# Order of the output projection in a hybrid attention block: eight token tiles between the last pair's steps, last pair's share by token halves

## The chip, the cores and the metric

One core of one Trainium2 chip. The metric is the device time of one execution in microseconds (us). All data is 32 bits wide. Matrix products run in the `fp32r` form: each operand is split into a high part and the low rest, and a product is made of three passes (high by high, high by low, low by high).

## What is computed

For 1024 tokens of width 1024, cut to what matters here:

```python
h = rms_norm(x, g_in)
qA, kA, vA, qB, kB, vB, qM, gate, qI, kI, wI = split(h @ w_in)
oA = dilated_mixture_attention(qA, kA, vA, slopes_a)      # 8 heads
oB = dsa_attention(qB, kB, vB, qI, kI, wI, slopes_b)      # 4 heads, top 256 keys, one key/value head
oM = memory_attention(qM, kM, vM)                         # 4 heads
o = concatenate([oA, oB, oM]) * silu(gate)
x = x + o @ w_out                                         # (1024 x 1024) @ (1024 x 1024)
return rms_norm(x, g_final)
```

The last two lines are what the change moves about.

## The kernel before, in words

Names: P = 128 (a tile of tokens or keys), HALF = 512, NP = 8 pairs of heads (in the order M, M, A, A, A, A, B, B; numbered 0 to 7), NT = 8 token tiles, STEPS = 64. Step s is pair s // 8, token tile s % 8. A tile i of an A or B pair looks at i + 1 key tiles (`key_tiles`). Its keys are worked on in one or two chunks of at most four tiles.

Each engine runs its own list in order, and semaphores tie the lists together. What a step s puts on each engine (loops over `range(STEPS + 1)`):

- TensorE: `scores(s)` (L1296: two banks `s_ps`), then for the step before `turn_prob(s-1, 0)` (L1371: transposes of the probabilities), a projection of w_in if one is planned (`fill`, L1260: 24 matmuls of 128x512 into `j_ps` or the lent bank `s_ps[0][:, 512:]`), `values(s-1, 0)` (L1395), and the same for the second chunk. A fill stands between a transpose and the values that wait for its copy; with two chunks it is cut in halves, one for each wait.
- VectorE: `add_bias(s, 0)`, `add_bias(s, 1)` (L1103 and the like: score plus distance table, row minimum), then `copy_probT(s-1, ...)` (L1112) which `values` waits for, after every fourth step `invert_sums` and `finish_group` (L1121 to L1134: the group's output times the gate), then the low parts of a query or key projection (`split_low`, L958), and at last low parts of output weights (L1175).
- ScalarE: the other half of the transposed copy (L813), two exponentials (L825), `evacuate` of the projection (L713 for a B query; L719 for a gate, with SiLU and its table load at L727 after the second half), then high parts of output weights (L849).
- GpSimd: low parts of the w_in tiles (`split_lo`, L578), the top-k masks (L612, L616), low parts of output weights with an even number (L624), and of the mixed tiles (L628, L633).
- SyncE issues every DMA, also in order.

`projection_of_step` sets where the projections stand. Pair 6 (steps 48 to 55) has its own gate at steps 50 and 51 and the query of pair 7 at steps 54 and 55.

The output projection. The gated outputs of pairs 0 to 6 are stored to DRAM in halves of the tokens (`store_mixed`) and read back by token tile (`load_mixed`, 448 KB); `mix_hi` (ScalarE, L797) and `mix_lo` (GpSimd, L628) split a tile, `last_hi` and `last_lo` do it for pair 7. The eight chunks of w_out (128 rows each) go to the columns of `h_hi` and `h_lo`, which are free once the last projection is done, so `wo_of_step` puts their splits at steps 56 to 59 (3, 2, 2, 1 chunks), through `WO_ROOMS` = 3 raw buffers. A unit (t, b) of `project_out` is token tile t by half b of the output columns: 8 pairs by 3 passes = 24 matmuls at L1442. `EARLY_OUT` lays seven units into steps 61 to 64:

```python
EARLY_OUT = {STEPS - 3: (None, (0, 0), None), STEPS - 2: ((0, 1), (1, 0), None),
             STEPS - 1: ((1, 1), (2, 0), None), STEPS: ((2, 1), (3, 0), (3, 1))}
```

The first place is before `values(s-1, 0)`, the second before the second chunk's values, the third at the end of the step. The other eight units (tiles 4 to 7, into `s_ps`) run after step 64. VectorE adds the residual to each unit (`add_residual`, L1142). ScalarE squares the finished rows (L866) and takes the root (L870), VectorE inverts it (`inverse_root`, L898 to L902) and multiplies by it and by g_final (`final_norm`, L1187): rows 0 to 3 together, then each of 4 to 7 alone. SyncE stores each row (L563).

## Time and profile before

| | us |
|---|---|
| median of 3 runs | 769.16 (765.81 to 771.03) |
| the profiled execution, its own time | 771.6 |
| its span, first to last instruction | 769.8 |

Times of the trace count from the start of the span. PE is TensorE, DVE is VectorE, ACT is ScalarE, POOL is GpSimd, SP is SyncE. `out<-in` names the tile written and a tile read. A bracket at the end of a row is the idle time of the engine before it and what ended it. A matmul's shown duration is longer than its share, since the next one starts before it is done. PEclk is the granted TensorE clock as a share of full speed. Steps can be told by L1296: `scores(48)` starts at 560.6, `scores(56)` at 622.1.

### The profile page before, as it was taken

The numbers are of one execution on the slowest core, as the hardware profiler recorded it, in microseconds if no ns is written. First come the engines' busy times: TensorE is split into PE (matmuls) and PEld (weight loads), VectorE is DVE, ScalarE is ACT, GpSimd is POOL, SyncE is SP. The second block draws the span as 40 slices with busy tenths as digits, with TensorE's granted clock in tenths as the row PEclk, the third lists the DMA queues.
The fourth block names the chain that finished last, engine by engine and source line by source line (L and its number), as shares of the span: only waits on it lengthen the run. The fifth ranks groups of instructions, "written<-read, shape, count | busy, mean of one in ns | idle before, by whom it ended". The sixth has DMA issues, their size and how long they took to land. (4 is left out here: it accounts for less than half of the span.)

```text
span 769.8 us, 11469 instructions
## 1 busy us (share of the span) xinstructions
PE 695.2 (90%) x4229; PEld 547.3 (71%) x4229; DVE 435.0 (57%) x1012; ACT 331.8 (43%) x633; POOL 131.4 (17%) x94
## 2 busy tenths in 40 slices
PE   2879999899999999899989998999978967899996
PEld 2667788666777777677767776777766755678884
DVE  4955775356565486547754885488633455332433
ACT  4666665343353344424442543355535346321411
POOL 1121001101220221131113111311140024011220
PEclk9999999999999999999999999999999996999999
DMA  8320002101101311211121112111110117204231
GB/s 311 87 56 27 28 28 82 28 1 41 42 28 42 97 55 42 82 42 29 42 83 43 28 42 83 42 29 42 28 69 15 29 41 231 88 13 159 103 120 55
DMA packets 53175, 48.76 MB, mean 63 GB/s; under 512 B 5744, under 2 KB 45696, under 8 KB 53120
## 3 DMA queue, kind: packets, MB, share of 16 engines
q1 hardware_dynamic: 53120, 48.02, 20.1%
q8 instruction: 35, 0.57, 0.3%
q14 instruction: 20, 0.16, 0.1%
HBM read 40.15 MB, written 7.86 MB: 62 GB/s over the span
## 5 line engine op out<-in xcount | busy, mean ns | idle before, releaser
L1260 PE MATMUL j_ps<-h_hi,w_hl 128*128 128x512 f32 (+2 forms) x624 | 205.2, 394 | 0.9 <-issue 0.9
L1260 PEld LDWEIGHTS j_ps<-h_hi,w_hl 128*128 128x128 f32 (+1 forms) x624 | 117.4, 189 | 24.9 <-issue 1.5
L578 POOL TENSOR_TENSOR w_hl<-w_raw,w_hl 128x1024 fp32r<-128x1024 f32 (+1 forms) x30 | 70.6, 2354 | 359.3 <-ACT w_hl L671 359.3
L1260 PE MATMUL j_ps<-h_lo,w_hl 128*128 128x512 f32 (+2 forms) x312 | 120.4, 386 | 0.0
L825 ACT ACTIVATE prob<-prob,nmax 128x256 f32<-128x256 f32 (+7 forms) x128 | 89.7, 703 | 50.7 <-DVE nmax L1103 44.3
L813 ACT ACTIVATE probT<-pt_ps 128x512 f32<-128x512 f32 (+3 forms) x88 | 41.3, 469 | 134.3 <-PE pt_ps L1371 133.7
L1260 PE MATMUL s_ps<-h_hi,w_hl 128*128 128x512 f32 x240 | 79.9, 402 | 1.1 <-POOL w_hl L578 1.1
L1371 PE MATMUL pt_ps<-ident,prob 128*128 128x128 f32 x496 | 76.5, 290 | 4.4 <-DVE gate L1130 3.8
L1371 PEld LDWEIGHTS pt_ps<-ident,prob 128*128 128x128 f32 x496 | 55.1, 145 | 25.9 <-issue 22.0
L1029 DVE TENSOR_SCALAR_CACHE_REDUCE picked<-idx,tk 128x384 f32<-128x384 f32 (+5 forms) x72 | 67.8, 942 | 1.4
L1260 PEld LDWEIGHTS j_ps<-h_lo,w_hl 128*128 128x128 f32 (+1 forms) x312 | 59.1, 189 | 10.8
L1112 DVE COPY probT<-pt_ps 128x512 f32<-128x512 f32 (+3 forms) x88 | 46.7, 530 | 32.3 <-PE pt_ps L1371 26.8
L1103 DVE CUSTOM_DVE_ANT_0 prob<-s_ps,bias 128x128 f32<-128x128 f32 (+7 forms) x64 | 45.9, 754 | 22.5 <-PE s_ps L1296 17.6
L1005 DVE SCALAR_TENSOR_TENSOR idx<-prob,w_i,idx 128x384 f32<-128x384 f32 (+5 forms) x42 | 40.2, 971 | 24.0 <-ACT prob L779 23.9
L1260 PEld LDWEIGHTS s_ps<-h_hi,w_hl 128*128 128x128 f32 x240 | 46.0, 191 | 10.6 <-issue 1.3
L1395 PE MATMUL o_ps<-probT,v_sb 128*64 128x128 f32 x576 | 42.0, 281 | 10.6 <-DVE probT L1112 10.6
L1395 PEld LDWEIGHTS o_ps<-probT,v_sb 128*64 128x64 f32 x576 | 30.7, 136 | 27.4 <-issue 26.3
L1260 PE MATMUL s_ps<-h_lo,w_hl 128*128 128x512 f32 x120 | 47.2, 393 | 0.0
L958 DVE SCALAR_TENSOR_TENSOR qk<-j_ps,qk 128x512 fp32r<-128x512 f32 (+2 forms) x25 | 15.6, 626 | 49.4 <-ACT qk L709 26.0
L1442 PE MATMUL j_ps<-h_hi,w_hl 128*128 128x512 f32 x128 | 41.6, 396 | 1.1 <-POOL w_hl L633 1.1
L1442 PE MATMUL s_ps<-h_hi,w_hl 128*128 128x512 f32 x128 | 39.6, 389 | 0.0
L1395 PE MATMUL o_ps<-probT,v_b 128*64 128x128 f32 x288 | 22.6, 294 | 17.1 <-DVE probT L1112 12.7
(213 smaller groups left out, 1074.3 us busy)
## 6 DMA issues: line engine op xcount, KB each, us to landing
w_raw<-in_w_in_dram SPq DMA_DIRECT2D x28, 512.0 KB, 3.6
bias<-in_a_tab_dram SPq DMA_DIRECT2D x8, 512.0 KB, 4.5
mixed_scratch<-gate SPq DMA_DIRECT2D x14, 256.0 KB, 2.4
bias<-mixed_scratch SPq DMA_DIRECT2D x8, 448.0 KB, 5.0
bias<-in_w_out_dram SPq DMA_DIRECT2D x6, 512.0 KB, 3.7
idx<-in_x_dram SPq DMA_DIRECT2D x4, 512.0 KB, 4.8
probT<-in_w_mem_kv_dram SPq DMA_DIRECT2D x4, 512.0 KB, 5.9
prob<-in_x_dram SPq DMA_DIRECT2D x4, 512.0 KB, 3.8
```

The lines of the kernel that those rows point to most:

```text
L578: pool.tensor_tensor(w_hl[:, w % 2, 1, :, 0:n], w_raw[:, :, 0:n], w_hl[:, w % 2, 0, :, 0:n].bitcast(F32), ALU.subtract).then_inc(w_lo_read ...
L813: act.activation(probT[:, g % 2, 0, 0:n, :], pt_ps[0][:, 0:n, :], ACT.Copy).then_inc(pt_ready[0], 1)
L825: act.activation(prob[:, a, s % 2, 0:n], prob[:, a, s % 2, 0:n], ACT.Exp, scale=-1.0, bias=nmax[:, a, s % 2:s % 2 + 1], accum_out=lsum[:, ...
L958: return dve.scalar_tensor_tensor(out=dst, in0=bank[rows, at:], scalar=scale, in1=hi.bitcast(F32), op0=ALU.mult, op1=ALU.subtract)
L1005: dve.scalar_tensor_tensor(out=x_slice(i), in0=relu[u % 4][:, 0:n], scalar=wt, in1=x_slice(i), op0=ALU.mult, op1=ALU.add).then_inc(idx_add ...
L1029: link(dve.tensor_scalar(some, xs, level, None, ALU.is_ge, ALU.add, accum_out=count))
L1103: dve.tensor_tensor_reduce(dst, s_ps[a][:, 0:n], table, scale, 3e38, ALU.add, ALU.min, low_out).then_inc(biased[a], 1)
L1112: dve.tensor_copy(probT[:, g % 2, 1, 0:n, :], pt_ps[1][:, 0:n, :]).then_inc(pt_ready[1], 1)
L1260: last = pe.matmul(bank[0:n, at:], a[:, k, 0:n], c[:, k, HALF * b + at:HALF * b + HALF], start=(k == 0 and q == 0), stop=(k == KD - 1 and ...
L1371: last = pe.transpose(pt_ps[a][:, n, :], prob[:, a, s % 2, P * k:P * k + P], ident[:, :])
L1395: last = pe.matmul(o_ps[DH * a:DH * a + DH, at], v, probT[:, g % 2, a, n, :], start=(k == 0), stop=(k == nk - 1))
L1442: last = pe.matmul(bank, a[:, p, :], c[:, p, cut], start=(p == 0 and q == 0), stop=(p == NP - 1 and q == 2))
```

## The change

- Pair 6 gets its four projections elsewhere: token half 0 of its gate at step 48, half 0 of pair 7's query at step 49, half 1 of the gate at step 51, half 1 of the query at step 53. The query of pair 7 goes to another place of `qk` (`Q_SLOT`).
- Output weights take the columns of `h_hi` and `h_lo` that each half of the last projection leaves: chunks 0 to 3 those of half 0, at steps 50, 51, 52, 53; chunks 4 and 5 at step 54, 6 and 7 at step 55. There are five raw buffers.
- Pairs 0 to 5 go through DRAM (384 KB for a tile). Pairs 6 and 7 are split on the chip by token halves: `part_hi` on ScalarE, `part_lo` on GpSimd, 128x512 each, at steps 53, 56, 60 and 64.
- Units run in the order of tiles 4, 5, 6, 7, 0, 1, 2, 3. Those of tiles 4 to 7 leave out pair 7 (21 matmuls) and stand in steps 56 to 60; those of tiles 0 to 3 (24 matmuls) in steps 60 to 64. Behind step 64 `project_last` makes pair 7's share of tiles 4 to 7, six matmuls each, and `add_last` adds it.
- The final norm: rows 0 to 3 are scaled by ScalarE (`scale_row`) and multiplied by g_final on GpSimd; rows 4 to 7 stay on VectorE, their roots in two groups of two. `inverse_root` has three `scalar_tensor_tensor` instead of four instructions behind the reciprocal. Several `tensor_tensor` of VectorE become `scalar_tensor_tensor`.

The core of the diff:

```diff
+ENDING = {0: (("gate", NP - 2), 0), 1: (("q", NP - 1), 0), 3: (("gate", NP - 2), 1), 5: (("q", NP - 1), 1)}
...
+    if p == NP - 2:
+        kind, b = ENDING.get(i, (None, None))
+        return (W_OF[kind], b) if kind else None
...
-WO_PER_STEP = [3, 2, 2, 1]
-WO_ROOMS = 3
+WO_AT = {STEPS - NT - 6: [0], STEPS - NT - 5: [1], STEPS - NT - 4: [2], STEPS - NT - 3: [3],
+         STEPS - NT - 2: [4, 5], STEPS - NT - 1: [6, 7]}
+WO_ROOM = [0, 1, 2, 3, 4, 0, 1, 2]
+MIXED_ROOM = [3, 2]
+
+OUT_TILES = [4, 5, 6, 7, 0, 1, 2, 3]
+LATE = [4, 5, 6, 7]
+
+FILL_OUT = {STEPS - 8: (None, None, (4, 0)),
+            STEPS - 7: ((4, 1), None, (5, 0)),
+            STEPS - 6: ((5, 1), None, (6, 0)),
+            STEPS - 5: ((6, 1), None, (7, 0)),
+            STEPS - 4: ((7, 1), None, (0, 0)),
+            STEPS - 3: ((0, 1), (1, 0), None),
+            STEPS - 2: ((1, 1), (2, 0), None),
+            STEPS - 1: ((2, 1), None, None),
+            STEPS: ((3, 0), None, (3, 1))}
+LENT_OUT = [(4, 0), (5, 0), (6, 0)]
+
+MIX_AT = {STEPS - NT - 1: [0], STEPS - NT: [1], STEPS - 7: [2], STEPS - 6: [3],
+          STEPS - 5: [4], STEPS - 4: [5], STEPS - 3: [6], STEPS - 2: [7]}
+
+PART_AT = {STEPS - NT - 3: (NP - 2, 0), STEPS - NT: (NP - 2, 1), STEPS - 4: (NP - 1, 0), STEPS: (NP - 1, 1)}
...
+        def wo_chunk(split, n):
+            at = HALF * (n // 4)
+            return split[:, 2 * (n % 4):2 * (n % 4) + 2, at:at + HALF]
...
         @block.sync
+                if at == 0:
                     load_wo(0)
                     load_wo(1)
+                if at == 1:
+                    load_wo(2)
+                    load_wo(3)
+                if at == 2:
+                    load_wo(4)
+                if at in (3, 4, 5):
+                    load_wo(at + 2)
+                if at == NT - 2:
+                    load_mixed(0)
+                if at == NT - 1:
+                    load_mixed(1)
+                    sp.dma_start(gf_row[:, :], g_final.unsqueeze(0).broadcast_to([P, D])).then_inc(gf_in, 16)
...
+                    for t in LATE[:3]:
+                        load_residual(t)
...
         @block.gpsimd
+            def part_lo(s):
+                p, g = PART_AT[s]
+                tokens = slice(HALF * g, HALF * g + HALF)
+                pool.wait_ge(part_hi_ready, PARTS.index((p, g)) + 1)
+                pool.tensor_tensor(qk[:, PART_SLOT[p] + 1, tokens], gates(p)[:, tokens],
+                                   qk[:, PART_SLOT[p], tokens].bitcast(F32), ALU.subtract).then_inc(part_lo_ready, 1)
...
+            part_lo(STEPS)
+            pool.wait_ge(gf_in, 16)
+            for t in range(4):
+                pool.wait_ge(y_scaled, t + 1)
+                pool.tensor_tensor(y_rows[t], y_rows[t], gf_row[:, :], ALU.mult).then_inc(y_final_pool, 1)
...
         @block.scalar
+            square_row(2)
+            square_row(3)
+            y_root(0, 0, 4)
...
+            act.wait_ge(y_inverse, 1)
+            scale_row(0)
+            square_row(4)
+            square_row(5)
+            y_root(1, 4, 6)
+            scale_row(1)
+            square_row(6)
+            scale_row(2)
+            square_row(7)
+            y_root(2, 6, 8)
+            scale_row(3)
...
         @block.vector
                 for n in [n for n in wo_of_step(s) if n % 2 == 1]:
                     dve.wait_ge(wo_hi_ready, n + 1)
-                    dve.tensor_tensor(wo_lo[:, n, :], wo_raw[n % WO_ROOMS],
-                                      wo_hi[:, n, :].bitcast(F32), ALU.subtract).then_inc(wo_lo_ready[1], 1)
+                    dve.scalar_tensor_tensor(out=wo_chunk(wo_lo, n), scalar=1.0,
+                                             in0=wo_raw[WO_ROOM[n]].rearrange("p (b c) -> p b c", b=2),
+                                             in1=wo_chunk(wo_hi, n).bitcast(F32), op0=ALU.mult,
+                                             op1=ALU.subtract).then_inc(wo_lo_ready[1], 1)
...
+            add_last(0)
+            start_norm(0, 0, 4)
+            dve.drain().then_inc(y_inverse, 1)
+            add_last(1)
+            add_last(2)
             dve.wait_ge(gf_in, 16)
+            start_norm(1, 4, 6)
+            final_norm(4)
+            add_last(3)
+            final_norm(5)
+            start_norm(2, 6, 8)
+            final_norm(6)
+            final_norm(7)
...
         @block.tensor
+            def project_last(n):
+                t = LATE[n]
+                if n == 0:
+                    pe.wait_ge(part_lo_ready, len(PARTS))
+                    for a in range(2):
+                        pe.wait_ge(biased[a], STEPS)
+                if n >= 2:
+                    pe.wait_ge(last_added, n - 1)
+                for b in range(2):
+                    for q, (a, c) in enumerate(parts_of(NP - 1, t, b)):
+                        last = pe.matmul(s_ps[n % 2][:, HALF * b:HALF * b + HALF], a, c, start=(q == 0), stop=(q == 2))
+                last.then_inc(out_done, 1)
```

## Rows read from the trace of the kernel before

**Rows 1.** The page, busy time by engine, and TensorE's clock in 40 slices.
```profile
PE 695.2 (90%) x4229; PEld 547.3 (71%) x4229; DVE 435.0 (57%) x1012; ACT 331.8 (43%) x633; POOL 131.4 (17%) x94
...
PEclk9999999999999999999999999999999996999999
```

**Rows 2.** TensorE by stretch: length, busy (instructions), clock, DMA share, GB/s.
```profile
560.60:622.10 61.50, 53.94 (x394) 0.94 0.11 35
622.10:659.60 37.50, 23.54 (x193) 0.82 0.56 184
659.60:718.60 59.00, 59.00 (x351) 1.00 0.21 65
```

**Rows 3.** The chain that ended last: start, us, engine, tile, line.
```profile
622.20 0.48 PE s_ps L1296 x6
...
668.14 5.49 PE j_ps L1442 x24
673.63 1.02 PE o_ps L1395 x16
...
681.30 1.60 PE s_ps L1296 x12
...
712.58 0.59 PE pt_ps L1417 x4
...
718.63 43.53 PE s_ps L1442 x192
```

**Rows 4.** TensorE in order of time: values that waited in steps 52 and 57.
```profile
591.85 1.09 PE L1395 MATMUL o_ps<-probT,v_b 128*64 128x128 f32 x16 [1.34 <-DVE probT L1112]
...
635.42 0.70 PE L1395 MATMUL o_ps<-probT,v_b 128*64 128x128 f32 x4 [4.03 <-DVE probT L1112]
```

**Rows 5.** VectorE in order of time, steps 54 to 58.
```profile
602.72 1.09 DVE L1103 CUSTOM_DVE_ANT_0 prob<-s_ps,idx 128x896 f32<-128x896 f32 x1 [3.41 <-PE s_ps L1296]
...
612.10 1.39 DVE L958 SCALAR_TENSOR_TENSOR qk<-j_ps,qk 64x512 fp32r<-64x512 f32 x2 [3.56 <-ACT qk L713]
...
624.08 0.29 DVE L1103 CUSTOM_DVE_ANT_0 prob<-s_ps,dist 128x128 f32<-128x128 f32 x1
...
631.46 2.98 DVE L1175 TENSOR_TENSOR h_lo<-bias,h_hi 128x1024 fp32r<-128x1024 f32 x1
...
636.88 1.23 DVE L1175 TENSOR_TENSOR h_lo<-bias,h_hi 128x1024 fp32r<-128x1024 f32 x1 [1.56 <-ACT h_hi L849]
```

**Rows 6.** ScalarE in order of time, gate's evacuation, a query's, weight splits.
```profile
588.16 1.28 ACT L727 ACT_TABLE_LOAD   x1
589.45 1.06 ACT L727 ACTIVATE gate<-gate 128x1024 f32<-128x1024 f32 x1
...
610.87 1.19 ACT L713 ACTIVATE qk<-j_ps 64x512 fp32r<-64x512 f32 x2 [2.59 <-PE j_ps L1260]
...
627.55 2.00 ACT L849 ACTIVATE h_hi<-bias 128x1024 fp32r<-128x1024 f32 x2
```

**Rows 7.** GpSimd and VectorE at the same moments, in order of time.
```profile
369.38 2.43 DVE L1032 SCALAR_TENSOR_TENSOR tk<-tk,rungs 128x1 f32<-128x1 f32 x1
369.43 2.37 POOL L578 TENSOR_TENSOR w_hl<-w_raw,w_hl 128x1024 fp32r<-128x1024 f32 x1 [14.33 <-ACT w_hl L671]
...
713.93 2.13 POOL L628 TENSOR_TENSOR w_hl<-bias,w_hl 128x896 fp32r<-128x896 f32 x1 [12.89 <-ACT w_hl L797]
713.99 0.69 DVE L1134 TENSOR_TENSOR v_sb<-o_ps,v_sb 128x512 f32<-128x512 f32 x1
```

**Rows 8.** ScalarE at the first root; the end of the chain.
```profile
723.42 1.28 ACT L870 ACT_TABLE_LOAD   x1
...
762.91 1.16 ACT qk L866 x2
765.49 1.28 DVE prob L1187
```

**Rows 9.** The page, DMA issues: KB each, median us to landing.
```profile
bias<-mixed_scratch SPq DMA_DIRECT2D x8, 448.0 KB, 5.0
```

More of the change, by code:

```diff
@@ L551, in _ @@
[L551 to L562 removed]
+                    load_residual(at - NT - 4)
@@ L708, in evacuate @@
                     elif what == "q" and PAIRS[p][0] == "A":
-                        last = act.activation(qk[:, 0, cut], bank[:, :], ACT.Copy, scale=query_scale(p, 0))
+                        last = act.activation(qk[:, Q_SLOT[p], cut], bank[:, :], ACT.Copy, scale=query_scale(p, 0))
                     elif what == "q":
@@ L712, in evacuate @@
                             rows = slice(DH * a, DH * a + DH)
-                            last = act.activation(qk[rows, 0, cut], bank[rows, :], ACT.Copy, scale=query_scale(p, a))
+                            last = act.activation(qk[rows, Q_SLOT[p], cut], bank[rows, :], ACT.Copy,
+                                                  scale=query_scale(p, a))
                     else:
@@ L872, in _ @@
-            for t in range(NT):
-                if t + 4 < EARLY + 2 or t >= EARLY and t + 2 < NT:
-                    ahead = t + 4 if t < EARLY else t + 2
-                    mix_hi(ahead)
-                    last_hi(ahead)
-                square_row(t)
-                if t >= EARLY - 1:
-                    y_root(t - EARLY + 1, 0 if t < EARLY else t, t + 1)
+                        act.wait_ge(wo_in[WO_ROOM[n]], 16 * (len(rooms_before(n)) + 1))
+                        act.wait_ge(j_done, use_number["w", N_W - 1, n // 4] + 1)
@@ new lines, in _ @@
+                        act.activation(wo_chunk(wo_hi, n), wo_raw[WO_ROOM[n]].rearrange("p (b c) -> p b c", b=2),
+                                       ACT.Copy).then_inc(wo_hi_ready, 1)
+                if s in MIX_AT and s <= STEPS - NT:
+                    act.wait_ge(j_done, projected(N_W - 1))
+                for n in MIX_AT.get(s, []):
+                    mix_hi(n)
+                if s in PART_AT:
+                    part_hi(s)
+                if STEPS - 2 <= s < STEPS:
+                    square_row(s - STEPS + 2)
@@ L921, in square_sum @@
                                               ALU.mult, ALU.add, stat[:, 0, r:r + 1]))
-                link(dve.tensor_tensor(stat[:, 0, r:r + 1], stat[:, 0, r:r + 1], partial, ALU.add))
+                link(dve.scalar_tensor_tensor(out=stat[:, 0, r:r + 1], in0=stat[:, 0, r:r + 1], scalar=1.0, in1=partial,
+                                              op0=ALU.mult, op1=ALU.add))
             chains = [0]
@@ L973, in split_low @@
                 else:
-                    part(qk[lower, 1, cut], lower, qk[lower, 0, cut], query_scale(p, 0))
-                    last = part(qk[upper, 1, cut], upper, qk[upper, 0, cut], query_scale(p, 1))
+                    hi, lo = qk[:, Q_SLOT[p], cut], qk[:, Q_SLOT[p] + 1, cut]
+                    part(lo[lower, :], lower, hi[lower, :], query_scale(p, 0))
+                    last = part(lo[upper, :], upper, hi[upper, :], query_scale(p, 1))
                 last.then_inc(j_split, 1)
@@ L1054, in choose @@
                     link(dve.tensor_scalar(cut8[:, 1, :], eight[:, :], extra, NEVER, ALU.is_ge, ALU.mult))
-                    link(dve.tensor_tensor(cut8[:, 2, :], cut8[:, 0, :], cut8[:, 1, :], ALU.add))
+                    link(dve.scalar_tensor_tensor(out=cut8[:, 2, :], in0=cut8[:, 0, :], scalar=1.0, in1=cut8[:, 1, :],
+                                                  op0=ALU.mult, op1=ALU.add))
                 elif slot == HALVINGS + 4:
@@ L1440, in project_out @@
-                for p in range(NP):
+                for p in range(NP - 2):
                     for q, (a, c) in enumerate(passes):
-                        last = pe.matmul(bank, a[:, p, :], c[:, p, cut],
-                                         start=(p == 0 and q == 0), stop=(p == NP - 1 and q == 2))
+                        pe.matmul(bank, a[:, p, :], wo_half(c, p, b), start=(p == 0 and q == 0), stop=False)
+                pairs = [NP - 2] + ([] if t in LATE else [NP - 1])
+                for p in pairs:
+                    pe.wait_ge(part_lo_ready, PARTS.index((p, t // 4)) + 1)
+                    for q, (a, c) in enumerate(parts_of(p, t, b)):
+                        last = pe.matmul(bank, a, c, start=False, stop=(p == pairs[-1] and q == 2))
@@ L1476, in _ @@
             assert m == len(uses)
-            for t in range(EARLY, NT):
-                for b in range(2):
-                    project_out(t, b)
+            for n in range(len(LATE)):
+                project_last(n)
 def distance_table():
```

288 lines of the change are left out of this document (145 added, 143 removed).

## The prediction

> **What bounds the kernel now.** I read the page first. TensorE is busy 90% of the span and its clock is full but for one slice [rows 1], so time is to be had only where it waits or runs at half clock, and behind its last matmul. Then TensorE by stretch, from `scores(48)` on [rows 2]: in pair 6 it is busy 53.9 of 61.5 us, from `scores(56)` to the first unit only 23.5 of 37.5 at a mean clock of 0.82, and from there on all the time at full clock. So the hole that units could fill lies in steps 56 to 60. The waits in it are values waiting for VectorE's copy: 1.34 us in a plain step, 4.03 where a low part of output weights stands ahead of it in VectorE's list [rows 4].
>
> Next the chain, for full-clock costs [rows 3]. A matmul of 128x512 costs 43.53/192 = 0.227 us, so 24 are 5.45 and 21 are 4.76. Values of four key tiles take 1.02, and transposing them as much (0.51 us for each key tile in all). Scores go from 0.48 (one tile) to 1.60 (eight), 8.3 for a pair's eight steps; turning the sums is 0.59.
>
> TensorE's work from 560.6 to the end of unit (3, 1), at 718.6: scores 16.5, transposes and values of steps 47 to 63 (80 key tiles) 41.0, five turns of sums 3.0, four projections and eight units 65.4: 125.9 of 158.0 us. **Lost: 32.1 us**, 11.8 of them in pair 6 and 20.3 behind it. Behind unit (3, 1) come 43.5 us of matmuls and 7.6 to the end of the span: 51.2.
>
> **The frame of the sum.** The change removes no matmul. By the end of (3, 1) it has made all units but the 24 matmuls of `project_last`: 81.6 us instead of 43.6, so the work ahead of that point is 163.9. Span after = 560.6 + 163.9 + L + R, with L the time lost ahead of it and R the rest. Before, L is 32.1 and R 51.2 with 38.0 less work.
>
> **Steps 57 to 64: the holes go.** Now a unit of 4.76 or 5.45 stands before the values of each step and mostly behind them too, and covers bias, exponentials and copies. I followed the other lists: each `mix_hi` waits for the unit two tiles back and, with `mix_lo` (1.8 us, from 2.13 for 896 columns [rows 7]), is ready three or more us ahead; tile loads (5.0 us [rows 9]) have a tile's two units, 10 us, for themselves; the residuals and g_final, issued as soon as the weights are split, have the time of step 56. The halves of pair 7 need 3.4 us from turned sums (two gate products 1.4, high part 0.6, low part 1.2, latencies) and have 4.8. Left are about 0.1 where (7, 0) follows (6, 1) into one bank, 0.8 and 0.9 at the second chunks of steps 63 and 64, and 1.0 of small change (53.0 measured against 52.5 summed from 665.6 to 718.6): **2.8 us**.
>
> **Steps 48 to 56: they come back in pair 6.** All eight weight splits now lie in pair 6, whose four projections cover four steps as before, but others. ScalarE needs 1.0 us for a chunk [rows 6], VectorE 1.23, GpSimd 2.37 [rows 5, 7]. Adding the bias costs VectorE 1.01 a head for seven key tiles and 0.21 for one (in pitch, from durations of 1.09 and 0.29 [rows 5]), so 0.13 more with each tile. Values start two of these, a copy (0.6) and 0.15 after VectorE is free or the scores are there.
> - Steps 48, 49: the fills cover the values, but the sums' bank (0.3) and the new query tile's low part on GpSimd stay: 1.1 us.
> - Step 50 (no fill): VectorE first splits the query of step 49, 1.19 + 1.39 after its fill [rows 5, 6]; then two biases. Values wait 2.6.
> - Step 52 (no fill): step 51 gives ScalarE the gate's second half: copy 0.6, table load 1.28, SiLU 1.06 [rows 6], then the high part of chunk 1, 1.0; VectorE's low part of chunk 1 waits for it and stands ahead of the bias of step 52. The bias starts 5.4 us after the fill instead of 2.1; values wait 1.34 + 3.3 = 4.7 [rows 4].
> - Step 54 (no fill): query evacuation 1.2, VectorE's split 1.4 and its chunk 3 (1.23), then biases 2.0 and copy: values wait 4.1, the second chunk's 0.6.
> - Step 55 (no fill): chunks 4 and 5. ScalarE 2.0; GpSimd's chunk 4 (2.37) runs when VectorE's chunk 5 arrives, and VectorE waits it out, as its 2.98 instead of 1.23 shows [rows 5]. Biases 2.3. Values wait 4.5 and 0.8.
> - Step 56: chunks 6 and 7 in the same way, small biases: 3.5 and 0.9.
>
> Sum 22.8. The edits themselves cost TensorE nothing; each wait is a hole with nothing to lay in it, since units can't start before the weights are whole. What is queued behind the late bias is the copy and all of the next step.
>
> **Clock.** Holes of 1.5 to 4 us before were followed by half clock (0.5 of full is 1.2 GHz): 0.06 and 0.18 missing from the mean of the first two stretches [rows 2] is 7 and 13 us at half clock. Holes as large as those of steps 52 to 56 should bring some 25 us of it. Half of a stretch is lost only where TensorE holds the chain up, not under the biases: by my count 0.8 behind step 50, 1.7 behind 52, 1.3 and 1.3 in 54 and 55, 2 to 3 in 56 and the first unit. I take **7**; bounds 2 (as little as pair 6 has now) and 12 (all 25 us).
>
> L = 2.8 + 22.8 + 7 = **32.6**, against 32.1. What pair 7 gains, pair 6 gives back.
>
> **The rest, R**, counted from the end of (3, 1). Add 0.7 and square 1.16 [rows 8] to 1.95; the root's table load 1.28 [rows 8] to 3.25; root and inverse to 4.35 (before, root and inverse took 1.4 in all, from 764.07 to 765.49; one small step less is 1.2). Meanwhile the first `project_last` and its add. ScalarE scales row 0 (1.0), squares rows 4 and 5 (1.15 each) to 7.7; root and inverse bring VectorE to 8.95. From there VectorE has four final products of 1.2 pitch [rows 8] and the last inverse (0.6), GpSimd three products of 2.37 (128x1024 [rows 7]). If they can't overlap they end 4.9 + 0.6 + 7.1 = 12.6 later, at 21.5. The last product ends 3.0 before the end of the span now (765.49 + 1.28 against 769.8). **R = 24.5**, though only 1.4 us of matmuls a tile are left: the row work that lay under 43.5 us of matmuls now lies behind them.
>
> Can they overlap? A VectorE instruction on one element a lane took 2.43 us, exactly as long as GpSimd's product beside it, while one with an operand in PSUM kept its 0.69 beside another [rows 7]. The final products and the inverse steps take both operands from SBUF, so I count them one after the other; turning `tensor_tensor` into `scalar_tensor_tensor` doesn't help, since the 2.43 was one. The Trainium skill says the same (SBUF — State Buffer, "Who interferes with whom": with two SBUF inputs beside a reading GpSimd the later one blocks for the whole instruction), and speaks against giving rows to GpSimd here. Without any such block the chain runs through ScalarE: scale, square, scale to 11.3, last add, square at 12.6, inverse 13.8, two products 16.3, and GpSimd's last row at 16.4, with 3.4 for a store queued behind two others: R = 19.8. These are the two bounds, with 26 where an unlucky order leaves a gap.
>
> **Sum.** 560.6 + 163.9 + 32.6 + 24.5 = 781.6 us of span, 11.8 more. Its own time is 1.8 above the span, and the profiled execution lies 2.4 above the median of the runs, so the median becomes **781**. It breaks even with L = 20.8.
>
> **Rivals.**
> - *Within 1% (761.5 to 776.9, about what a measurement can tell from no change).* Clock 2 and no block in the tail: L = 27.6, R = 19.8, span 771.9, time **771**. For it: after 657 holes of 1.6 us didn't lower the clock. Against: the 4 us holes of steps 52 to 55, and [rows 7].
> - *Faster: pair 6 loses no more than now.* One mechanism: the weight splits of steps 51 to 55 end before VectorE would start the next bias, as a chunk of 1.23 could if ScalarE reached its high part early. Then L = 11.8 + 2.8 and R = 19.8: span 758.9, **758**. It decides at L below 13 with that tail, that is where the six long waits shrink by half. For it: ScalarE and VectorE are each busy under half the span [rows 1], and the holes of pair 7 surely go. Against: in step 57 just this order gave 4.03 [rows 4], and in both lists the split stands ahead of what `values` needs.
> - *The change doesn't fill pair 7*, because rows, residuals or mixed tiles arrive late: each late tile adds up to 5, the time goes to 785 and beyond. The slack above speaks against it; it is the upper end.
>
> **Chances.** Forecast with the late-tile case 0.58, within 1% 0.26, faster 0.16. The range takes in the same case whole and most of the faster one, and above it clock 12 with a tail of 26: 760 to 788.
>
> **What the profile will show.** Right: values of steps 52, 54 and 55 that wait over 3.5 us for VectorE's copy, with the low part of a chunk ahead of it; clock near 0.75 between `scores(54)` and the first unit, which ends 80 to 90 us after `scores(48)`; TensorE busy without a hole in steps 57 to 62; unit (3, 1) ending near 757; 20 to 26 us from there to the end, and inverse steps or final products of VectorE stretched beside GpSimd's. Wrong: the first unit ended before 635 (the splits were hidden), or a last row stored under 20 us after (3, 1), or holes in steps 57 to 61 with a releaser that is a DMA or a mixed tile.

## The result, and the profile after

The changed kernel takes **782.38 us** (median of 4 runs, 780.33 to 785.29) against 768.66 for the kernel before on the same chip (the three runs of above and a fourth): ratio 1.018, interval 1.0145 to 1.0211. It is slower by almost 14 us, and its profiled execution has a span of 780.8 us where the sum gave 781.6.

I read the page of the changed kernel first, in the same three lines as [rows 1]:

```profile
PE 695.7 (89%) x4229; PEld 546.2 (70%) x4229; DVE 437.3 (56%) x993; ACT 334.8 (43%) x631; POOL 144.7 (19%) x94
...
PEclk9999999999999999999999999999999789999996
```

The work is the same: 4229 matmuls, 695.7 us busy after 695.2. So the 11 us of span are not work but waits, clock and an end in which TensorE has nothing to do. The clock row shows a dip of two slices ahead of the last stretch at full clock, where before there was one, and a last slice at 6 where there was a 9.

Then TensorE by stretch, the answer to [rows 2]. The cuts are `scores(48)`, the end of the first unit, the end of unit (3, 1) and the end of the span; columns are length, busy time of TensorE, of its weight loads, VectorE, ScalarE and GpSimd, granted clock, DMA share and GB/s:

```profile
560.21:646.73 86.52, 68.03 (x475) 52.54 (x473) 36.88 (x72) 39.33 (x73) 25.87 (x11) 0.90 0.26 90
646.73:754.73 108.00, 106.38 (x630) 84.07 (x631) 31.25 (x64) 26.74 (x54) 13.66 (x8) 1.00 0.14 43
754.73:780.80 26.07, 5.96 (x24) 3.98 (x22) 17.85 (x24) 11.69 (x18) 12.05 (x4) 0.72 0.40 161
```

The middle row is what the change was for: 106.4 of 108.0 us busy at full clock, the holes of the last pair are gone. The first row has the idle time that took their place, 18.5 us. The last row is the end: 26.1 us, of which TensorE works 6.0, where before 43.5 of the last 51.2 were matmuls.

The waits of the first row, from TensorE in order of time, beside [rows 4]:

```profile
582.94 0.66 PE L1509 MATMUL o_ps<-probT,v_b 128*64 128x128 f32 x8 [2.53 <-DVE probT L1207]
...
598.23 1.40 PE L1509 MATMUL o_ps<-probT,v_b 128*64 128x128 f32 x16 [4.44 <-DVE probT L1207]
...
617.40 1.98 PE L1509 MATMUL o_ps<-probT,v_b 128*64 128x128 f32 x16 [3.98 <-DVE probT L1207]
...
628.18 1.09 PE L1509 MATMUL o_ps<-probT,v_b 128*64 128x128 f32 x16 [1.56 <-DVE probT L1207]
...
635.92 1.54 PE L1509 MATMUL o_ps<-probT,v_b 128*64 128x128 f32 x16 [2.73 <-DVE probT L1207]
```

These are the first values of steps 50, 52, 54, 55 and 56. I follow the largest wait, 4.44, backward through two engines. ScalarE and VectorE in order of time, beside [rows 6] and [rows 5]:

```profile
591.44 1.28 ACT L805 ACT_TABLE_LOAD   x1
592.73 1.06 ACT L805 ACTIVATE gate<-gate 128x1024 f32<-128x1024 f32 x1
593.70 1.04 ACT L943 ACTIVATE h_hi<-bias 128x1024 fp32r<-128x1024 f32 x1
```

```profile
594.77 1.23 DVE L1276 SCALAR_TENSOR_TENSOR h_lo<-bias,h_hi 128x1024 fp32r<-128x1024 f32 x1 [8.46 <-ACT h_hi L943]
595.91 0.82 DVE L1198 CUSTOM_DVE_ANT_0 prob<-s_ps,idx 128x640 f32<-128x640 f32 x1
```

VectorE has stood still for 8.46 us, since the high part comes behind the gate's table load and SiLU; the bias of step 52, whose scores had ended at 592.8, starts only at 595.91, and the values wait for it.

Two later chunks, 5 on VectorE and 4 on GpSimd, show the two engines beside each other, as in [rows 5] and [rows 7]:

```profile
622.34 2.55 DVE L1276 SCALAR_TENSOR_TENSOR h_lo<-bias,h_hi 128x1024 fp32r<-128x1024 f32 x1 [1.45 <-ACT h_hi L943]
```

```profile
621.44 2.37 POOL L708 TENSOR_TENSOR h_lo<-w_raw,h_hi 128x1024 fp32r<-128x1024 f32 x1 [5.80 <-ACT h_hi L943]
```

The same instruction that takes 1.23 alone takes 2.55, and it ends at 624.89, 1.1 us after GpSimd's (623.81), as if it had got under way only then.

And the end, VectorE and then GpSimd (beside [rows 8]):

```profile
766.11 2.25 DVE L1291 SCALAR_TENSOR_TENSOR bias<-bias,stat,gf_row 128x1024 f32<-128x1024 f32 x1
768.27 2.30 DVE L986 TENSOR_SCALAR stat<-stat 128x2 f32<-128x2 f32 x1
...
771.63 1.28 DVE L1291 SCALAR_TENSOR_TENSOR w_raw<-w_raw,stat,gf_row 128x1024 f32<-128x1024 f32 x1
772.83 3.36 DVE L1291 SCALAR_TENSOR_TENSOR dist<-dist,stat,gf_row 128x1024 f32<-128x1024 f32 x1
```

```profile
760.30 2.38 POOL L719 TENSOR_TENSOR gate<-gate,gf_row 128x1024 f32<-128x1024 f32 x1 [7.53 <-ACT gate L960]
764.07 6.48 POOL L719 TENSOR_TENSOR idx<-idx,gf_row 128x1024 f32<-128x1024 f32 x2 [1.38 <-ACT idx L960]
771.92 3.19 POOL L719 TENSOR_TENSOR idx<-idx,gf_row 128x1024 f32<-128x1024 f32 x1 [1.38 <-ACT idx L960]
```

Three of VectorE's instructions are stretched: 2.25 and 3.36 instead of 1.28, and a step on two numbers a lane, 2.30 instead of 0.17. Together 5.2 us. GpSimd is stretched too: two products that would take 4.7 take 6.48, and the last takes 3.19 instead of 2.37.

Below, D is the time from `scores(48)` to the end of unit (3, 1), R the rest of the span, T their sum; in the kernel before T is 209.2, in the changed one D is 194.5, R 26.1 and T 220.6. T leaves out the 560 us ahead, which no edit touches and which end between 556.6 and 561.6 in the profiled executions. D, R and T come from one execution each, while each time below is a median, and executions of one kernel differ by several us; so a price read from D, R or T is a price in the profile.

### The profile page after: what moved, and what is told of

It reads as the page before. It is cut to its first block and busy times, and to the rows that moved or that the text cites. A ratio compares the mean times of both kernels' runs of the same rounds, so it can differ in the third digit from the quotient of the medians.

```text
span 780.8 us, 11455 instructions
## 1 busy us (share of the span) xinstructions
PE 695.7 (89%) x4229; PEld 546.2 (70%) x4229; DVE 437.3 (56%) x993; ACT 334.8 (43%) x631; POOL 144.7 (19%) x94
## 5 line engine op out<-in xcount | busy, mean ns | idle before, releaser
L1371 PE MATMUL s_ps<-h_hi,w_hl 128*128 128x512 f32 x240 | 79.7, 400 | 1.0 <-POOL w_hl L649 1.0
L1207 DVE COPY probT<-pt_ps 128x512 f32<-128x512 f32 (+3 forms) x88 | 46.7, 530 | 36.1 <-PE pt_ps L1485 30.6
L1560 PE MATMUL j_ps<-h_hi,w_hl 128*128 128x512 f32 x156 | 51.6, 399 | 0.0
L1509 PEld LDWEIGHTS o_ps<-probT,v_sb 128*64 128x64 f32 x576 | 30.6, 136 | 25.2 <-issue 25.2
L1371 PE MATMUL o_ps<-h_hi,w_hl 128*128 128x512 f32 (+1 forms) x96 | 33.9, 392 | 2.8 <-POOL w_hl L649 2.8
```

What stands on the lines that cost most here:

```text
L1207: dve.tensor_copy(probT[:, g % 2, 1, 0:n, :], pt_ps[1][:, 0:n, :]).then_inc(pt_ready[1], 1)
L1371: last = pe.matmul(bank[0:n, at:], a[:, k, 0:n], c[:, k, HALF * b + at:HALF * b + HALF], start=(k == 0 and q == 0), stop=(k == KD - 1 and ...
L1509: last = pe.matmul(o_ps[DH * a:DH * a + DH, at], v, probT[:, g % 2, a, n, :], start=(k == 0), stop=(k == nk - 1))
L1560: pe.matmul(bank, a[:, p, :], wo_half(c, p, b), start=(p == 0 and q == 0), stop=False)
```

## The experiments

My theory had four parts: waits behind VectorE's low parts, half clock behind the waits, VectorE and GpSimd shutting each other out at the end, and row work bared at the end. The rival for each was that the loss sits elsewhere and the edit moves nothing. Every ratio is to the kernel before as it was timed beside that experiment: 767.26 us for e1 to e4, 769.71 for e5 to e8 (another chip), 769.02 for e9 to e11.

**e1: all low parts of output weights on GpSimd.**

```diff
-                for n in [n for n in wo_of_step(s) if n % 2 == 0]:
+                for n in wo_of_step(s):
                     pool.wait_ge(wo_hi_ready, n + 1)
...
-                for n in [n for n in wo_of_step(s) if n % 2 == 1]:
-                    dve.wait_ge(wo_hi_ready, n + 1)
-                    dve.scalar_tensor_tensor(out=wo_chunk(wo_lo, n), scalar=1.0,
...
```

> The changed kernel with all eight low parts of the output weights on GpSimd, none on VectorE. Theory 1 (on record: in steps 52 to 56 the values wait because a low part stands ahead of the bias in VectorE's list): the wait in step 52 falls from 4.4 us to about 3.2 (the high part still delays ScalarE's half of the copy), in step 54 from 4.0 to 2.8, in step 55 VectorE's 2.55 goes and in step 56 the wait falls from 2.7 to about 1; the first unit (4, 0) ends 4 to 6 us earlier than 646.7, the whole takes about 777 us. GpSimd has 2.37 us a chunk and is idle there; it becomes late only if its last chunk ends behind the sums of step 56. Theory 2 (the low parts are off the path, the holes come from half clock and the missing projections): waits stay within 0.5 us of what they were, time within 2 us of 782.

775.36 us against 767.26: 1.0114 (1.0067 to 1.016), D 190.6, R 26.0. Two of the long waits shrank, from 4.44 and 3.98 (and that of step 56 from 2.73 to 0.88):

```profile
593.25 1.09 PE L1503 MATMUL o_ps<-probT,v_b 128*64 128x128 f32 x16 [1.48 <-ACT probT L907]
...
610.87 1.43 PE L1503 MATMUL o_ps<-probT,v_b 128*64 128x128 f32 x16 [2.73 <-DVE probT L1207]
```

The releaser of the first is now ScalarE: in its list the copy still stands behind the gate and the high part. What is left in step 54 stands, in VectorE's list, behind the query's split, which no run here moves. The wait of step 52 fell further than the 3.2 expected, but a new one of 1.14 opened behind it, for VectorE's copy of the inverted sums. The moved low part runs on GpSimd at that moment, and the copy takes 2.32 instead of the 0.43 it has there in the changed kernel:

```profile
593.10 2.32 DVE L1217 COPY linv<-lsum 128x512 f32<-128x512 f32 x1
```

```profile
592.79 2.36 POOL L708 TENSOR_TENSOR h_lo<-bias,h_hi 128x1024 fp32r<-128x1024 f32 x1 [9.67 <-ACT h_hi L943]
```

So VectorE's low parts cost 4 us of D. TensorE's idle time in D fell only from 20.1 to 15.6, so most of the holes have another cause, and the time at half clock did not fall at all: 17 us in both profiles.

**e2: the end without GpSimd's products** (it leaves out the product with g_final for rows 0 to 3, and stores them when they are scaled).

```diff
-            pool.wait_ge(gf_in, 16)
-            for t in range(4):
-                pool.wait_ge(y_scaled, t + 1)
-                pool.tensor_tensor(y_rows[t], y_rows[t], gf_row[:, :], ALU.mult).then_inc(y_final_pool, 1)
...
-                    sp.wait_ge(y_final_pool, t + 1)
+                    sp.wait_ge(y_scaled, t + 1)
```

> The changed kernel without the product by g_final for rows 0 to 3 (left out; these rows are stored as ScalarE scaled them), so GpSimd does nothing behind the last part. Theory 1 (the final products of VectorE and GpSimd block each other): VectorE's stretched instructions (2.25, 2.30 and 3.36 us where 1.28, 0.17 and 1.28 are their own length) go back to these, 5.2 us in all, and the time from the end of unit (3, 1) to the end of the span falls from 26.1 to about 21, the whole to about 777 us. Theory 2 (the tail is bound by ScalarE's squares and scalings): 25 us or more stay.

777.8 us, 1.0158 (1.0097 to 1.0219), which the time alone doesn't tell from the changed kernel's 1.018. The profile does: D is 194.8 as it was, R 20.1 instead of 26.1. VectorE's stretched lines are back at their own length:

```profile
764.37 1.28 DVE L1287 SCALAR_TENSOR_TENSOR bias<-bias,stat,gf_row 128x1024 f32<-128x1024 f32 x1
765.67 0.17 DVE L982 TENSOR_SCALAR stat<-stat 128x2 f32<-128x2 f32 x1
...
768.10 1.28 DVE L1287 SCALAR_TENSOR_TENSOR dist<-dist,stat,gf_row 128x1024 f32<-128x1024 f32 x1
```

So in the profile three products of 2.4 us on an engine that was otherwise free cost 6 us in all: 5.1 up to the end of VectorE's last product, which is the stretching, and 0.9 in the stores behind it. What remains of R, 20, is row work that GpSimd doesn't disturb.

**e3: unread matmuls in the holes.** 8, 14, 14, 12 and 10 matmuls of 512 columns into a bank that nothing reads then, ahead of the first values of steps 50, 52, 54, 55 and 56.

```diff
+IDLE_MMS = {50: 8, 52: 14, 54: 14, 55: 12, 56: 10}
...
+                if s in IDLE_MMS:
+                    wait_evacuated(pe, m - 1)
+                    for _ in range(IDLE_MMS[s]):
+                        pe.matmul(j_ps[:, :], kk_b[:, 0, 0:P], kk_b[:, 0, 0:HALF], start=True, stop=True)
                 if s >= 1:
                     values(s - 1, 0)
```

> The changed kernel with matmuls whose result nobody reads laid into the holes before the first values of steps 50, 52, 54, 55 and 56 (8, 14, 14, 12 and 10 of 128x512, 0.227 us each at full clock). It tells what the half clock costs. Theory 1 (7 us on record; the trace shows 17 us at half clock between 599 and 640, in which TensorE's own instructions are stretched by some 5 to 6 us): the clock stays full from 575 on and unit (4, 0) ends 3 to 5 us earlier in spite of 13 us more matmuls; the whole about 778 us. Theory 2 (the holes are set by VectorE and ScalarE alone, the clock costs nothing): the same 782, or up to 3 us more where a hole is smaller than what was laid in.

777.43 us, 1.0144 (1.0099 to 1.0189), with 58 matmuls more. The interval reaches up to the changed kernel's ratio, but its four times (777.04 to 778.32) all lie below that kernel's four (780.33 to 785.29). TensorE from `scores(48)` to the end of (3, 1), first the changed kernel and then this one:

```profile
560.21:754.73 194.52, 174.42 (x1103) 136.61 (x1102) 68.13 (x136) 66.07 (x127) 39.53 (x19) 0.96 0.19 64
```

```profile
558.30:749.20 190.90, 181.54 (x1161) 142.24 (x1160) 67.99 (x135) 66.39 (x127) 39.61 (x19) 1.00 0.20 66
```

The granted clock is 1.00 instead of 0.96. 58 unread matmuls at 0.227 are 13.2 us, so the kernel's own matmuls took 168.3 instead of 174.4: **half clock costs TensorE 6.1 us in the changed kernel**. Of them 3.6 arrive in D. The holes take back the other 2.5: idle time and fillers together are 22.6 us, the idle time before was 20.1. Only in step 50 is it the fillers, which outlast their hole by 0.6. Most of it is step 55, first in the changed kernel and then in this one:

```profile
622.09 2.93 PE L1407 MATMUL s_ps<-kk_b,qk 64*128 64x512 f32 x12
624.94 1.67 PE L1485 MATMUL pt_ps<-ident,prob 128*128 128x128 f32 x8
```

```profile
617.47 1.66 PE L1408 MATMUL s_ps<-kk_b,qk 64*128 64x512 f32 x12
619.06 1.09 PE L1486 MATMUL pt_ps<-ident,prob 128*128 128x128 f32 x8
...
624.00 1.09 PE L1510 MATMUL o_ps<-probT,v_b 128*64 128x128 f32 x16 [1.08 <-DVE probT L1208]
```

At full clock scores and transposes are done sooner, but the values still wait for VectorE's copy, so the hole is 3.85 us (620.15 to 624.00) instead of 1.56. From the start of the scores to the values it is 6.1 us at half clock and 6.5 at full: half clock cost the path nothing there.

**e4: step 51's high part ahead of the gate.**

```diff
-                    if projection_of_step(s):
+                    if projection_of_step(s) and s != 51:
                         evacuate(m)
                         m += 1
                     for n in wo_of_step(s):
...
+                    if s == 51:
+                        evacuate(m)
+                        m += 1
```

> The changed kernel with one edit: in step 51 ScalarE takes the high part of chunk 1 before it evacuates the gate (copy, table load, SiLU). Theory 1 (the wait of 4.4 us in step 52 is the chain gate, table, SiLU, high part, low part, bias): the wait falls to about 1.3 us, the half clock behind it goes, unit (4, 0) ends 3 to 5 us earlier, the whole about 778 us. Theory 2 (the wait is the table load and SiLU alone, as 1.34 us before): it falls by less than 1 us.

A miss by time: 780.67 us, 1.0192 (1.0145 to 1.024), not told from the changed kernel. In the profile the wait did what was asked of it, 4.44 to 1.33, but the time at half clock, which should have gone with it, is 17 us as before:

```profile
593.95 1.09 PE L1512 MATMUL o_ps<-probT,v_b 128*64 128x128 f32 x16 [1.33 <-DVE probT L1210]
```

D was 190.4 there. But that execution took 775.72 us and the other three 780.15 to 782.95, so their median shows no gain. The cause of the wait is shown, its price in time isn't.

**e5: the end put in another order.** Unit (3, 0) at the end of step 64, then the four `project_last`, and (3, 1) last; rows 4 to 7 are normed as one group before row 3, GpSimd takes rows 0 to 2 only.

```diff
-            STEPS: ((3, 0), None, (3, 1))}
+            STEPS: (None, None, (3, 0))}
...
             for n in range(len(LATE)):
                 project_last(n)
+            project_out(3, 1)
...
+                if s == STEPS:
+                    start_norm(0, 0, 3, 3)
+                    dve.drain().then_inc(y_inverse, 1)
...
-            add_last(0)
-            start_norm(0, 0, 4)
-            dve.drain().then_inc(y_inverse, 1)
-            add_last(1)
-            add_last(2)
+            for n in range(4):
+                add_last(n)
             dve.wait_ge(gf_in, 16)
-            start_norm(1, 4, 6)
+            start_norm(1, 4, 8, 7)
             final_norm(4)
-            add_last(3)
+            add_out(3, 1)
             final_norm(5)
-            start_norm(2, 6, 8)
+            start_norm(2, 3, 4, 8)
+            final_norm(3)
             final_norm(6)
             final_norm(7)
```

> The changed kernel with another order behind step 64: unit (3, 0) at the end of the step, then the four last projections of tiles 4 to 7, then unit (3, 1); rows 0 to 2 are normed as one group while TensorE still works, rows 4 to 7 as a second, row 3 alone at the end; GpSimd has the products of rows 0 to 2 only. Theory 1 (26.1 us lie behind the last long unit because the row work of all eight rows starts there): now only two unnormed rows' worth of latency and about five products of VectorE stand behind (3, 1), some 10 us instead of 26; 0.9 us is lost where (3, 0) no longer covers the first values of step 64. Time about 767 us. Theory 2 (the row work is so much that wherever it starts, it ends at the same time: VectorE has about 18 us of adds, inverses and products from the end of (3, 0) on): the tail behind (3, 1) stays over 18 us and the time over 775.

775.52 us against 769.71, 1.0076 (1.0041 to 1.011). R fell from 26.1 to 10.0, but D rose from 194.5 to 201.1: my 767 had forgotten that the four `project_last`, 24 matmuls and 5.4 us, move ahead of the point from which R is counted. T is 211.1, a gain of 9.5, though this execution, 771.2, lies 4.3 below its kernel's median; by the ratios, 1.0076 after 1.018, the gain is 1.0%. VectorE's last lines show why R is short: GpSimd is done by then, nothing is stretched, and only one small group of steps stands between the products.

```profile
761.29 0.15 DVE L988 TENSOR_SCALAR stat<-stat 128x1 f32<-128x1 f32 x1
...
762.49 1.28 DVE L1296 SCALAR_TENSOR_TENSOR idx<-idx,stat,gf_row 128x1024 f32<-128x1024 f32 x1
...
764.89 1.28 DVE L1296 SCALAR_TENSOR_TENSOR dist<-dist,stat,gf_row 128x1024 f32<-128x1024 f32 x1
```

**e6: e5 with e1 and e4.** Its diff is the three above.

> e5 with the edits of e1 (low parts of the output weights on GpSimd) and e4 (high part of chunk 1 before the gate) added. e1 and e4 each took about 4 us from the stretch between scores(48) and the end of (3, 1), partly the same half clock behind step 52. Theory 1: together 5 to 7 us, so about 760 us, under the kernel before. Theory 2 (they remove the same microseconds, those of step 52): 4 us, 763 us.

766.15 us, 0.9942 (0.9909 to 0.9974): a little faster than the kernel before. The median is 9.4 us below e5's, more than either theory gave. The profile shows less of it: T is 208.3, D 198.2. The waits of steps 52, 54 and 56 are 1.34, 2.73 and 0.88, yet D is only 2.9 below e5's. The clock took the rest: in this profile 24 us are at half clock (580 to 587 and 620.5 to 638.5), in e5's and the changed kernel's 17. This execution, 768.3, lies 2.2 above its median and e5's 4.3 below, so the two profiles show less than the gain, and how much of the clock's share belongs to the kernel and how much to the execution stays open.

**e7: e6 with unread matmuls** (8, 2, 6, 5 and 2 in steps 50, 52, 54, 55 and 56, cut to what is left of the holes).

> e6 with matmuls whose result nobody reads in the holes that are left (8, 2, 6, 5 and 2 in steps 50, 52, 54, 55 and 56). e3 had full clock throughout with 58 of them and was 3.6 us shorter up to the end of (3, 1). Theory 1 (half clock still stretches the path in steps 54 to 56): 2 to 3 us less than e6. Theory 2 (too few of them keep the clock up, or what they save they cost): within 1 us of e6.

**760.42 us (758.85 to 761.54), 0.9881 (0.9837 to 0.9925): the fastest of all, faster than both kernels.** Against e6 it gains 5.7 us, twice what was expected. TensorE up to its last matmul, in e6 and in e7:

```profile
558.25:756.47 198.22, 182.81 (x1126) 143.23 (x1124) 69.78 (x146) 75.69 (x141) 54.20 (x26) 0.94 0.21 71
```

```profile
558.05:748.70 190.65, 179.56 (x1149) 139.73 (x1147) 70.11 (x146) 75.60 (x141) 54.48 (x26) 1.00 0.22 74
```

23 instructions more, 7.6 us less. 23 times 0.227 is 5.2, so the kernel's own matmuls took 174.3 instead of 182.8: 8.5 us were clock, against an execution of e6 that lies above its median.

**e8: the kernel before with all low parts on GpSimd.** Is the mending of e1 just as good without the change?

```diff
-                for n in [n for n in wo_of_step(s) if n % 2 == 0]:
+                for n in wo_of_step(s):
                     pool.wait_ge(wo_hi_ready, n + 1)
...
-                for n in [n for n in wo_of_step(s) if n % 2 == 1]:
-                    dve.wait_ge(wo_hi_ready, n + 1)
-                    dve.tensor_tensor(wo_lo[:, n, :], wo_raw[n % WO_ROOMS],
...
```

> The kernel before, with the low parts of its eight chunks of output weights all on GpSimd. It asks whether the hole of step 57 was the same mechanism. Theory 1: the wait of 4.03 us in step 57 falls to about 1.2, those of steps 59 and 60 by 1 us, half clock from 633 to 643 mostly goes; GpSimd is done with its eighth chunk (8 times 2.37 from 628.7) by 650, before the first unit at 659. The first unit starts 4 to 8 us earlier, time 762 to 765 us. Theory 2 (other waits take its place: the mixed tiles' split by GpSimd comes later and the first unit waits for it): within 2 us of 768.

No: 769.62 against 769.71, 1.0026 (0.9995 to 1.0057). The 4.03 of [rows 4] is 1.11, but a hole of 5.10 opened a step later, for ScalarE's copy:

```profile
636.18 1.12 PE L1391 MATMUL o_ps<-probT,v_b 128*64 128x128 f32 x8 [5.10 <-ACT probT L813]
```

ScalarE in order of time says what it stood for:

```profile
633.10 1.06 ACT L849 ACTIVATE h_hi<-bias 128x1024 fp32r<-128x1024 f32 x1 [3.28 <-DMA bias<-in_w_out_dram]
634.80 1.06 ACT L849 ACTIVATE h_hi<-bias 128x1024 fp32r<-128x1024 f32 x1 [0.65 <-DMA bias<-in_w_out_dram]
635.76 0.37 ACT L813 ACTIVATE probT<-pt_ps 128x256 f32<-128x256 f32 x1
```

With three rooms the next raw chunk can be loaded only when a low part has freed one, and the high part waits in ScalarE's list ahead of the copy.

**e9: e8 with five rooms in the kernel before.**

```diff
-WO_ROOMS = 3
+WO_ROOMS = 5
...
-        wo_raw = [bias[:, 0, :], bias[:, 1, :], w_raw[:, :, :].rearrange("p k m -> p (k m)")]
+        wo_raw = [bias[:, 0, :], bias[:, 1, :], w_raw[:, :, :].rearrange("p k m -> p (k m)"),
+                  v_sb[:, 1, :, :].rearrange("p t f -> p (t f)"), picked[:, :]]
...
```

> The kernel before with five rooms for raw output weights (v_sb[:, 1] and picked added, all five loaded at step 56) and all low parts on GpSimd; nothing else moved. Theory 1 (with three rooms GpSimd's row of low parts frees them late, ScalarE's next high part waits for its load and the copies of the transposed probabilities stand behind it): the waits of 5.10 and 1.80 us for ScalarE's copies in steps 58 and 59 fall to some 1.1 each, the 4.03 of step 57 is 1.1 as in the run with GpSimd alone, and the half clock around 634 to 648 shrinks; 765 to 767 us. Theory 2 (ScalarE and GpSimd are late for another reason, GpSimd's 19 us of low parts themselves): the waits stay and the time is 769 to 770.

767.95 against 769.02, 0.9979 (0.995 to 1.0007). The two waits fell as the first theory said, to 0.61 and 0.74, and T to 207.6, but a wait of 2.23 came in step 61. Here as in e11 ScalarE now stands for the mixed tiles, which go into the rooms `bias`; their loads are issued when GpSimd has split the last chunks that lie there. The time is just above the 765 to 767 expected and isn't told from no change.

**e10: the kernel before with unread matmuls** (6, 14, 5, 5, 8 and 6 in steps 56 to 61), **and e11: with e9's edits too** (and 4 instead of 14 in step 57, whose hole is smaller there).

```diff
+IDLE_MMS = {56: 6, 57: 14, 58: 5, 59: 5, 60: 8, 61: 6}
...
+                if s in IDLE_MMS:
+                    wait_evacuated(pe, len(uses) - 1)
+                    for _ in range(IDLE_MMS[s]):
+                        pe.matmul(j_ps[:, :], kk_b[:, 0, 0:P], kk_b[:, 0, 0:HALF], start=True, stop=True)
```

> The kernel before, with 6, 14, 5, 5, 8 and 6 unread matmuls of 512 columns (kk_b by kk_b into j_ps) ahead of the first values of steps 56 to 61, nothing else changed. Theory 1 (holes cost twice, once as idle time and once as half clock behind them): the 13.6 us at half clock from 633.3 to 643.5 and 650.3 to 653.7 run at full clock, 6.8 us less of clock, from which any unread matmul that outlasts its hole is taken: 763 to 766 us. Theory 2 (the half clock here is the price of waits that no filler mends, since the fillers wait in order too): 769 to 771.

> Both edits on the kernel before: five rooms and all low parts on GpSimd, and 6, 4, 5, 5, 8 and 6 unread matmuls in steps 56 to 61. It says what the order of the kernel before is worth once its holes and its clock are mended, beside 760.42 us for the changed kernel with its tail, its low parts and its clock mended. Theory 1 (the two gains add, 3 us of holes and 5 of clock): 761 to 763 us, so that moving units between the steps is worth at most 1 to 2 us of its own. Theory 2 (the interleaved order carries a gain of its own): 765 us or more.

e10: 769.4, 0.9995 (0.997 to 1.0021). e11: 770.49, 1.0008 (0.9982 to 1.0034). By time the second theory holds in both, by mechanism only half of it does. TensorE up to its last matmul, in the kernel before and in e10:

```profile
560.60:762.15 201.55, 180.03 (x1126) 141.88 (x1124) 80.22 (x166) 73.46 (x144) 38.30 (x23) 0.95 0.25 86
```

```profile
561.58:760.66 199.08, 184.60 (x1170) 145.78 (x1168) 80.29 (x166) 73.50 (x144) 38.42 (x23) 0.99 0.26 87
```

The clock did rise. The 44 fillers are 10.0 us, so the kernel's own matmuls took 174.6 instead of 180.0; but fillers and idle time are 24.5 us, where the idle time was 21.5. So 3.0 of 5.4 us of clock are lost again, and as in e3 little of it to fillers that are too long (0.4 in step 56). In steps 58 and 59 the values still wait for VectorE behind the fillers:

```profile
639.73 0.66 PE L1396 MATMUL o_ps<-probT,v_b 128*64 128x128 f32 x8 [1.22 <-DVE probT L1113]
...
644.74 0.88 PE L1396 MATMUL o_ps<-probT,v_b 128*64 128x128 f32 x12 [1.50 <-DVE probT L1113]
```

From the end of the transposes these two holes are 2.4 and 2.7 us, where they were 1.15 and 1.05: VectorE sets the pace there, and what TensorE does faster it waits for. The 2.5 us that are left in the profile the medians don't show. In e11 the price moved on: its longest wait is in step 61, 3.21, and ScalarE's list names the cause:

```profile
646.44 0.95 ACT L804 ACTIVATE w_hl<-bias 128x896 fp32r<-128x896 f32 x1 [4.42 <-DMA bias<-mixed_scratch]
```

So the change does carry a gain of its own: e7 has 760.42 (ratio 0.9881) against 769.4 and 770.49 (0.9995 and 1.0008) for the old order with its waits and its clock mended as far as these edits go, T 200.7 against 206.7 and 206.9. Its matmuls are as many; 174.3 and 174.6 us of them stand beside 16.4 us of idle time and fillers in e7 and 24.5 in e10. The 8 us of difference are less idle time, and they lie in the last pair: up to `scores(56)` idle time and fillers are 11.3 us in e7 and 7.6 in e10, behind it 5.0 and 16.9. That is the interleaved units, together with what came with them (five rooms, parts split on the chip); no run takes these apart. The end is not in this sum: from the last matmul on e7 takes 10.0 us and e10 7.6.

## Why the prediction was right, point by point

**The frame held.** 560.6 + 163.9 + L + R was 781.6. In the profile 560.2 + 163.9 + 30.6 + 26.1 is 780.8. L missed by 2.0 us one way and R by 1.6 the other, and inside L the waits missed by 4.3 and the clock by 1.4 the other way: that the sum is off by only 0.8 is luck.

**The last pair: right.** The holes are gone; behind the first unit 3.7 us are lost where I had 2.8.

**Pair 6: right in kind, 4 us too large.** The waits sum to 18.5, not 22.8. Steps 50, 52 and 54 came out as worked: 2.53, 4.44 and 3.98 for 2.6, 4.7 and 4.1. The term that was mis-sized is step 55: 1.56 instead of 4.5. I had charged the wait and the clock in full and separately, but `scores(55)` and the transposes behind it ran at half clock (2.93 and 1.67 us, in e3 1.66 and 1.09) while VectorE caught up. With the clock held, in e3, that hole is 3.85: 2.3 us of the miss are half clock that had already filled it, 0.6 are a hole priced too high. Step 56, 2.73 for 3.5, is only priced too high: it is 2.74 in e3 too. What e1 and e4 add: step 52 has two holders of one hole, VectorE's low part and ScalarE's gate ahead of the high part; with either mended the wait falls to 1.5 or 1.3, and with both, in e6, to 1.34 and no further.

**Clock: 7 forecast, 6.1 by e3.** The profile has 17 us at half clock up to the first unit, not 25. Beside the waits (18.5) and the stretch behind the first unit (3.7) L holds 8.4 us more; e3 puts a direct price of 6.1 on the clock, and the other 2.3 no run takes apart. Of the 6.1 the kernel would get back 3.6, as e3's D shows, since some of the half clock lies beside VectorE's work. The granted clock between `scores(54)` and the first unit was 0.81, not near 0.75. In this sum the rival's clock of 2 us is too little; as a price on the path, 3.6 is nearer to its 2 than to my 7.

**The end: 24.5 forecast, 26.1 measured.** That VectorE and GpSimd would take turns was right, and e2 shows it by its absence: R 20.1, near the lower bound of 19.8 worked out for no block (e2 leaves the products out altogether, where that bound had them beside VectorE's). That is also what the Trainium skill says (SBUF — State Buffer, "Who interferes with whom"), and the rows of the final products agree: 2.25 and 3.36 instead of 1.28. What I had not sized is where the block falls. It took the one small step between two chains, the variance of the last rows (2.30 instead of 0.17), on which root, inverse and both last products wait, and the last product of all (3.36). The inverse steps that I named were not hit. The small step reads one tile and not two, so what I took from the Trainium skill doesn't cover it. Up to the end of VectorE's last product the sum was right, 21.5 us after (3, 1) in both, but by luck: it counted three products of GpSimd in full, 7.1 us, where the profile has 5.2 of stretching (GpSimd's first product was over before VectorE's first began), and it left out the last add between the products, 1.1, and the small steps around it. The 1.6 us that are missing lie behind the last product: 4.6 us to the end of the span where I took 3.0 from the kernel before; three rows are stored there within 1.1 us.

**The rivals.** *Within 1%* needed two small terms and got neither. *Faster* had the right place: with the splits mended, the clock held and another order at the end, e7 has 760.42, where this rival gave 758. It decides at the holes of pair 6, as said, but also at the clock, which that rival had left out. That the two numbers are near is luck: the rival had a loss of 14.6 us up to (3, 1) and e7 has 21.3 with its fillers, and its end is shorter than the 19.8 by an edit that the rival didn't have. *Late tiles* did not occur: no wait of TensorE behind 646.73 names a DMA or a mixed tile.

**Of my signs** five held (first unit at 86.5 after `scores(48)`, waits over 3.5 in steps 52 and 54, no hole in steps 57 to 62, (3, 1) at 754.7 where I had near 757, final products of VectorE stretched beside GpSimd's); the wait of step 55, the clock of 0.75 and an end within 26 us did not, by the amounts above.

## What to carry to other kernels

Work that moves to fill one hole takes its preparation with it: look for what now stands ahead of the critical copy in every in-order list of the stretch it moves to, not at the engine's share of the span. Count half clock and wait together: a wait behind half clock is partly paid already (1.56 us, and 3.85 with the clock held), so holding the clock gives back only what doesn't lie beside the work of the engine that is waited for. And a wait that is closed can leave the clock as it was (17 us of half clock with and without e1 or e4). Where matmuls used to cover row work at the end, put the last long matmul work behind the rows whose norm takes longest, and give GpSimd no product of two SBUF tiles beside VectorE's there.

## What the runs showed of the hardware that was not expected

- Unread matmuls can pay for themselves. In e7 23 of them (5.2 us of TensorE) made the kernel 5.7 us faster by the medians of e6 and e7 and 7.6 by D, with the granted clock at 1.00 instead of 0.94. They don't where TensorE waits for VectorE all the same: in e10 3.0 of 5.4 us came back as longer waits, and the median, 769.4, shows no gain.
- A step of VectorE on 128x2 takes 2.30 us instead of 0.17 beside GpSimd's product of 128x1024, and in e1 a copy of 128x512 with one input takes 2.32 instead of 0.43 beside GpSimd's low part. With the 2.43 of one element a lane in [rows 7] that is three lengths of VectorE's work and one time, about that of GpSimd's instruction (2.4).
- The blocking goes both ways. Two products of GpSimd that take 2.37 each took 6.48 together, with one of VectorE's final products (763.77) ahead of them and the next (766.11) starting within them. One by one they are 3.3 and 3.2 us, so both were held up; the times fit a waiting VectorE instruction that got in between the two, which the profile doesn't show directly.
